# Projection rows prepared three tiles ahead, with the norm's weight and shift applied as columns behind the transpose

**Profiler page.** The page is one execution under the profiler, slowest core; times in us unless marked ns, Lnnn a source line. Parts: engine busy times, 40 slices in busy tenths (PEclk is TensorE's granted clock), DMA queues, the critical chain, the costliest instruction groups (busy, mean ns, idle before and its releaser), DMA issues.

```text
span 2374.8 us, 35408 instructions; the slowest of 8 cores (2359.7 to 2374.8 us)
## 1 busy us (share of the span) xinstructions
PE 1850.2 (78%) x12884; PEld 1098.5 (46%) x12884; DVE 996.5 (42%) x1143; ACT 1124.5 (47%) x1183; POOL 613.8 (26%) x555
## 2 busy tenths in 40 slices
PE   5577867777786688788888888788668888887799
PEld 2234534444453566666666666533323333333344
DVE  0233333333332535446354333166645555555222
ACT  1243433444342578677677787623235545544000
POOL 1456665666564200000000000045520000000000
PEclk8789988989997899999999999889878888888799
DMA  9823323323323313213211105134362222221533
GB/s 230 144 91 89 95 80 94 106 81 98 103 85 104 101 23 99 85 37 112 79 52 41 41 1 94 32 116 148 126 86 27 27 27 27 27 22 14 120 107 107
DMA packets 149747, 188.76 MB, mean 79 GB/s; under 512 B 57718, under 2 KB 119542, under 8 KB 146828
## 3 DMA queue, kind: packets, MB, share of 16 engines
q1 hardware_dynamic: 90412, 156.49, 22.0%
q0 software_dynamic: 59168, 30.02, 10.4%
HBM read 172.35 MB, written 44.12 MB: 91 GB/s over the span
## 4 chain that ended last, share of the span: by engine, by line
PE 42%; ACT 18%; issue 14%; DVE 10%; POOL 10%; DMA 4%; ACTq 0%; SPq 0%; DVEq 0%; POOLq 0%
ACT arena L987 11%; PE psum L1470 9%; PE psum L923 8%; PE psum L1483 6%; PE psum L899 6%; POOL arena L694 6%; PE psum L433 4%; POOL arena L701 3%; PE psum L1301 3%; DVE arena L1527 2%; DVE arena L1529 2%; PE psum L404 2%; ACT arena L1504 2%; DVE arena L624 2%; ACT arena L501 1%
## 5 line engine op out<-in xcount | busy, mean ns | idle before, releaser
L987 ACT ACTIVATE arena<-psum 128x1536 bf16<-128x1536 f32 x392 | 549.5, 1441 | 180.2 <-PE psum L899 125.2
L923 PE MATMUL psum<-arena 128*128 128x256 bf16 x2304 | 322.2, 277 | 113.9 <-ACT arena L987 113.6
L1470 PE MATMUL psum<-arena 128*128 128x512 bf16 x1408 | 369.3, 429 | 0.0
L433 PE MATMUL psum<-arena 128*128 128x512 bf16 x1312 | 336.2, 417 | 1.4 <-DVE arena L635 1.4
L899 PE MATMUL psum<-arena 96*128 96x256 bf16 x2304 | 324.3, 278 | 9.8 <-DVE arena L1035 6.9
L923 PEld LDWEIGHTS psum<-arena 128*128 128x128 bf16 x2304 | 205.9, 98 | 203.6 <-issue 168.1
L899 PEld LDWEIGHTS psum<-arena 96*128 96x128 bf16 x2304 | 226.4, 99 | 47.8 <-issue 15.8
L1470 PEld LDWEIGHTS psum<-arena 128*128 128x128 bf16 x1408 | 149.2, 108 | 199.4 <-issue 76.4
L433 PEld LDWEIGHTS psum<-arena 128*128 128x128 bf16 x1312 | 137.1, 107 | 172.5 <-issue 57.1
L624 DVE TENSOR_REDUCE arena<-arena 128x8 f32<-128x512 f32 x82 | 56.1, 684 | 309.5 <-ACT arena L521 309.4
L404 PE MATMUL psum<-arena 128*128 128x128 bf16 x528 | 48.8, 247 | 176.0 <-POOL arena L694 176.0
(11 more groups left out here) (145 smaller groups left out, 2190.3 us busy)
## 6 DMA issues: line engine op xcount, KB each, us to landing
arena<-xw SPq DMA_DIRECT2D x80, 512.0 KB, 4.3
arena<-ada_w SPq DMA_DIRECT2D x32, 512.0 KB, 3.7
arena<-wup POOLq DMA_DIRECT2D x44, 256.0 KB, 5.2
arena<-ada_w SPq DMA_DIRECT2D x8, 1024.0 KB, 16.0
arena<-w_in POOLq DMA_DIRECT2D x8, 1024.0 KB, 49.3
VS<-arena SPq DMA_DIRECT2D x16, 512.0 KB, 3.5
KS<-arena SPq DMA_DIRECT2D x16, 512.0 KB, 3.3
SGS<-arena SPq DMA_DIRECT2D x8, 1024.0 KB, 6.7
```

What stands on the lines that cost most here:

```text
L433: mm = e.matmul(bank(zb), lhsT=hv[:, k, :], rhs=W[:, k, col:col + 512], start=k == 0, stop=k == 7)
L923: mm = e.matmul(bank(out_bank(slot), 256), lhsT=Vaug[hb_][:, 2 * n + ktl, :], rhs=PT[n_e % 3][:, 2 * i + ktl, :], start=first and ktl == 0 ...
L987: e.activation(out=pf[:, 0:n], in_=psum[:, it["sp"] * 1536:it["sp"] * 1536 + n], func=AF.Exp).then_inc(ex_s, 1)
L1470: mm = e.matmul(bank(j % 6), lhsT=W[:, k, which * 128:(which + 1) * 128], rhs=h2T[:, k, c * 512:(c + 1) * 512], start=k == 0, stop=k == 7)
```

**Timings so far.**

| what | value |
|---|---|
| median of 3 runs | 2442.38 us (2374.66 to 2447.71) |
| the profiled execution, own time | 2376.31 us |
| its span, slowest core | 2374.8 us |
| spans of the 8 cores | 2359.7 to 2374.8 us |
| granted TensorE clock, core by core | 0.903 to 0.910 |
| busy: TensorE, weight loads | 1850.2 us (78%), 1098.5 us (46%) |
| busy: ScalarE, VectorE, GpSimd | 1124.5 us (47%), 996.5 us (42%), 613.8 us (26%) |
| chain that ended last, by engine | PE 42%, ACT 18%, issue 14%, DVE 10%, POOL 10%, DMA 4% |

**Reference program.**

```python
h = rms_norm(x, norm1_g[l]) * (1 + scale1) + shift1       # scale1, shift1: columns of silu(c) @ ada_w + ada_b
z = h @ w_in[l]
q, k, v, p, g_attn, g_pool = jnp.split(z, split_at, axis=-1)
q = rms_norm(heads(q), q_norm_g[l]);  k = rms_norm(heads(k), k_norm_g[l])
attn = moba_attention(q, k, heads(v), rel_bias)
...                                                        # pooling branch, gates, w_out
h2 = rms_norm(x, norm2_g[l]) * (1 + scale2) + shift2       # then the channel sub-layer
```

**Patch.** The modulation's first 2048 columns (shift1, scale1) are no longer 64 matmuls with a broadcast of c, read from PSUM as rows copied to all partitions. VectorE sums `ada_w` times c over eight loads into one accumulator, and 16 matmuls with a column of ones give the sums as columns: 16 of them, one per 128 channels. All eight loads have a buffer of their own. The rows are only scaled by their root (`hb`, straight from x). The weight `G1c` and the shift `mod1c` are applied per channel, in eight instructions of VectorE, when the transposes leave PSUM. v is copied by ScalarE instead of VectorE, GpSimd's shift is gone, and scaling runs three tiles ahead instead of two, with four x buffers and three of `hb` and of `knp`. The transposes of k come two tiles behind their projection instead of one, at most one pair of gates follows a tile instead of two, and the loads of Wqp and Wg wait for the modulation's sum.

```diff
-            gate_step.append(waiting[:2])
-            waiting = waiting[2:]
+            gate_step.append(waiting[:1])
+            waiting = waiting[1:]
...
         def tensor_mod(e):
-            e.wait_ge(cbc_s, 1)
-            for kt in range(8):
-                e.wait_ge(adaw_in[kt % 4], 16 * (kt // 4 + 1))
-                for c in range(4):
-                    mm = e.matmul(bank(c), lhsT=cbc[:, kt, :], rhs=adaw[kt % 4][:, c * 512:(c + 1) * 512], start=kt == 0, stop=False)
-                mm.then_inc(modmm_s, 1)
...
+            e.wait_ge(mod0_s, 8)
+            for ct in range(16):
+                mm = e.matmul(bank(5, 1, off=ct), lhsT=aacc0[:, ct * 128:(ct + 1) * 128], rhs=onesm[:, 0:1], start=True, stop=True)
+            mm.then_inc(modmm_s, 1)
...
         def tensor_projections(e):
             tensor_tr_h(e, 0)
-            e.wait_ge(Wkv_in[0], 16)
-            e.wait_ge(Wkv_in[1], 16)
-            for pos in range(NPOS + 1):
+            tensor_mod(e)
+            for pos in range(NPOS + 2):
...
-                    if order[pos - 1] < 64:
-                        tensor_tr_kq(e, "k", pos - 1)
+                if pos >= 2 and order[pos - 2] < 64:
+                    tensor_tr_kq(e, "k", pos - 2)
...
+        def scalar_v(e, pos):
...
+            e.copy(Vst[gv].rearrange("p h (t d) -> p h t d", d=64)[:, :, tlv, :],
+                   bank(RING[gi % 4]).rearrange("p (h d) -> p h d", d=64)).then_inc(v_s, 1)
...
         def scalar_projections(e):
...
-                    scalar_hT(e, pos + 1)
-                if pos + 3 < NPOS:
-                    scalar_xsq(e, pos + 3)
+                if pos + 4 < NPOS:
+                    scalar_xsq(e, pos + 4)
...
         def vector_mod(e):
...
+            for kt in range(8):
+                e.wait_ge(adaw_in[kt], 16)
+                if kt == 0:
+                    e.tensor_scalar(out=aacc0, in0=adaw[0], scalar1=cact[:, 0:1], scalar2=None, op0=ALU.mult).then_inc(mod0_s, 1)
+                else:
+                    e.wait_ge(mod0_s, kt)
+                    e.scalar_tensor_tensor(out=aacc0, in0=adaw[kt], scalar=cact[:, kt:kt + 1], in1=aacc0, op0=ALU.mult, op1=ALU.add).then_inc(mod0_s, 1)
...
         def vector_xscale(e, pos):
-            if pos >= 2:
-                e.wait_ge(hb_s, pos - 1)
-            e.scalar_tensor_tensor(out=tmp[pos % 2], in0=xt[pos % 3], scalar=sm[:, 2:3], in1=G1rep, op0=ALU.mult, op1=ALU.mult).then_inc(tmp_s, 1)
+            if pos >= 3:
+                e.wait_ge(tr_s, pos - 2)
+            e.tensor_scalar(out=hb[pos % 3], in0=xt[pos % 4], scalar1=sm[:, 2:3], scalar2=None, op0=ALU.mult).then_inc(hb_s, 1)
+
+        def vector_hT(e, pos):
...
+            for k in range(8):
+                v = e.tensor_scalar(out=dst[:, k, :], in0=bank16(tr_bank(pos))[:, k * 128:(k + 1) * 128], scalar1=G1c[:, k:k + 1], scalar2=mod1c[:, k:k + 1],
+                                    op0=ALU.mult, op1=ALU.add)
+            v.then_inc(hT_s, 1)
...
         def vector_projections(e):
+            vector_hT(e, 0)
+            for pos in range(NPOS + 1):
+                if pos >= 1:
+                    if has_q(pos - 1):
+                        vector_nmul(e, "q", pos - 1)
+                    else:
+                        vector_nmul(e, "k", pos - 1)
+                if pos + 1 < NPOS:
+                    vector_hT(e, pos + 1)
+                if pos + 3 < NPOS:
+                    vector_xscale(e, pos + 3)
...
                     vector_nsum(e, "k", pos)
-                if pos + 2 < NPOS:
-                    vector_xscale(e, pos + 2)
-                if wt < 64:
-                    vector_v(e, pos)
-                    vector_nmul(e, "k", pos)
-                if own(wt) or wt >= 64:
+                    if has_q(pos):
+                        vector_nmul(e, "k", pos)
+                if has_q(pos):
                     vector_nsum(e, "q", pos)
-                    vector_nmul(e, "q", pos)
...
         def gpsimd_mod(e):
+            for pos in range(4):
+                gpsimd_xrs(e, pos)
+            e.wait_ge(mod0_s, 8)
             e.dma_start(out=Wqp[:, :, 0:512], in_=win_v[:, :, 0:512]).then_inc(Wqp_in[0], 16)
             e.dma_start(out=Wqp[:, :, 512:1024], in_=win_v[:, :, 1536:2048]).then_inc(Wqp_in[1], 16)
-            e.wait_ge(modmm_s, 8)
-            e.wait_ge(ident_s, 1)
...
-        def gpsimd_hb(e, pos):
-            e.wait_ge(tmp_s, pos + 1)
-            if pos >= 2:
-                e.wait_ge(tr_s, pos - 1)
-            e.tensor_tensor(out=hb[pos % 2], in0=tmp[pos % 2], in1=shift1rep, op=ALU.add).then_inc(hb_s, 1)
```

More of the change, by code:

```diff
@@ L112, in build_nc @@
         cact = G([8], F32)
+        ada1c = G([16], F32)
+        g1c = G([8], F32)
+        mod1c = G([16], F32)
+        G1c = G([8], F32)
         GM = Alloc(2.5, 26.5)
         gate2rep = GM([1024], F32)
-        shift1rep = GM([1024], F32)
-        G1rep = GM([1024], F32)
+        GM([2048], F32)
         gate1rep = GM([1024], F32)
@@ L126, in build_nc @@
         Wkv = T0([8, 1024], BF16)
-        xt = [T0([1024], F32) for _ in range(3)]
-        tmp = [T0([1024], F32) for _ in range(2)]
-        hb = [T0([1024], BF16) for _ in range(2)]
+        xt = [T0([1024], F32) for _ in range(4)]
+        hb = [T0([1024], BF16) for _ in range(3)]
         hTs = [T0([8, 128], BF16) for _ in range(2)]
-        knp = [T0([512], BF16) for _ in range(2)]
+        knp = [T0([512], BF16) for _ in range(3)]
         sq = [T0([512], F32) for _ in range(2)]
@@ L137, in build_nc @@
         T1a = Alloc(129, 184)
-        adawB = [T1a([2048], F32) for _ in range(2)]
-        identf = T1a([128], F32)
+        adaw = [T1a([2048], F32) for _ in range(6)]
         T1 = Alloc(129, 184)
@@ L154, in build_nc @@
         TA = Alloc(184.5, 206)
-        adawA = [TA([2048], F32) for _ in range(2)]
-        cbc = TA([8, 128], F32)
-        adaw = [adawA[0], adawB[0], adawA[1], adawB[1]]
+        adaw += [TA([2048], F32) for _ in range(2)]
+        identf = TA([128], F32)
         TK = Alloc(205, 206)
@@ L296, in build_nc @@
         ct_no = {}
[L297 to L304, removed]
+        for pos in range(NPOS + 2):
+            if pos >= 2 and order[pos - 2] < 64:
+                ct_no["k", pos - 2] = len(ct_no)
+            if 1 <= pos <= NPOS and (own(order[pos - 1]) or order[pos - 1] >= 64):
+                ct_no["q", pos - 1] = len(ct_no)
+        cT_in, g1c_in, ada1c_in, gk_in, gq_in, hflag_in = (sem(n) for n in ("cT_in", "g1c_in", "ada1c_in", "gk_in", "gq_in", "hflag_in"))
+        adaw_in = [sem("adaw_in%d" % i) for i in range(8)]
         Wkv_in = [sem("Wkv_in%d" % i) for i in range(2)]
@@ L307, in build_nc @@
         Wg_in = [sem("Wg_in%d" % i) for i in range(4)]
[L308 to L312, removed]
+        xt_in = [sem("xt_in%d" % i) for i in range(4)]
+        const_s, idsel_s, ident_s, cact_s = (sem(n) for n in ("const", "idsel", "ident", "cact"))
+        mod0_s, modmm_s, mod1_s, gq_s = (sem(n) for n in ("mod_acc", "mod_mm", "mod_cols", "gq"))
+        xsq_s, xrs0_s, xrs_s, hb_s, tr_s, hT_s, hTh_s = (
+            sem(n) for n in ("x_sq", "x_rs0", "x_rs", "x_scaled", "h_tr", "hT_done", "hTh_done"))
         mm_s, ctmm_s, ct_s = (sem(n) for n in ("proj_mm", "kq_tr", "kq_copied"))
@@ L324, in hT_of, with sync_x @@
             return hTg[(wt // 8) % 2][:, :, (wt % 8 - 6) * 128:(wt % 8 - 5) * 128]
+        has_q = lambda pos: own(order[pos]) or order[pos] >= 64
+        tr_bank = lambda pos: 0 if pos % 2 == 0 else 7
+        def sync_x(e, pos):
+            wt = order[pos]
+            if pos >= 4:
+                e.wait_ge(hb_s, pos - 3)
+            e.dma_start(out=xt[pos % 4], in_=xw_v[wt] if wt < 64 else xh_d[wt - 64]).then_inc(xt_in[pos % 4], 16)
         def sync_proj(e):
@@ L329, in sync_proj @@
             for kt in range(8):
-                if kt >= 4:
-                    e.wait_ge(modmm_s, kt - 3)
-                e.dma_start(out=adaw[kt % 4], in_=adaw_v[kt, :, 0:2048]).then_inc(adaw_in[kt % 4], 16)
+                e.dma_start(out=adaw[kt], in_=adaw_v[kt, :, 0:2048]).then_inc(adaw_in[kt], 16)
                 if kt == 1:
-                    e.dma_start(out=g1r, in_=g1rep_d).then_inc(g1r_in, 16)
+                    e.dma_start(out=g1c, in_=g1c_d).then_inc(g1c_in, 16)
+                    e.dma_start(out=ada1c, in_=ada1c_d).then_inc(ada1c_in, 16)
                     e.dma_start(out=gkcol, in_=gkcol_d).then_inc(gk_in, 16)
@@ L337, in sync_proj @@
                     e.dma_start(out=hflag, in_=hflag_d).then_inc(hflag_in, 16)
[L338 to L343, removed]
+                if kt >= 4:
+                    sync_x(e, kt - 4)
+            for pos in range(4, 7):
+                sync_x(e, pos)
+            for pos in range(NPOS + 3):
+                if pos + 7 < NPOS:
+                    sync_x(e, pos + 7)
                 if pos == 2:
-                    e.wait_ge(modrow_s, 2)
+                    e.wait_ge(mod0_s, 8)
+                    e.wait_ge(ident_s, 1)
```

(130 more changed lines are left out.)

50 lines of the change are left out of this document (18 added, 32 removed).

**After the run.** Faster: a run takes 7.1% less time than it did.

| | before | after |
|---|---|---|
| median | 2409.74 us (2374.66 to 2447.71, 4 runs) | 2207.65 us (2204.12 to 2211.46, 4 runs) |
| profiled execution, own time and span | 2376.31 us, 2374.8 us | 2209.83 us, 2208.3 us |
| first projection matmul | 74.1 us | 64.2 us |
| last projection matmul | 748.2 us | 579.9 us |
| first exponential of attention | 793.5 us | 627.7 us |

In some executions one die is granted a lower clock and takes some per cent longer; ratios are of the undisturbed executions alone, so the 2409.74 us does not enter them. The ratio is 0.9292, with a 95% interval of 0.9261 to 0.9324: 7% faster. The spans differ by 166.5 us (2374.8 - 2208.3), and attention starts 165.8 us earlier (793.5 - 627.7): all of the gain lies ahead of attention. The slices of the page after, 55.2 us each, answer to those shown of before; the projections now end in the eleventh.

What follows compares the result with a forecast made beforehand. A loop of hand-overs, not an engine, was taken to bound the kernel; 91 + 20 + 10 = 121 us, less some 6 for collisions, gave 115 us off 2376.31 us: 2261 us, 8 in 10 between 2225 and 2320.

Steps and rivals of the forecast that it cites:

- The chain of waits that it named: Projection tiles before attention: matmuls, square, sum, GpSimd's root, then its 2.34 us shift releasing the transposes; 11.55 us per tile.
- the steady periods: Seven periods of eight tiles behind the first, ahead of attention: 13 us less each, 91 us together.
- the first period: First eight-tile period, 51.00 us busy in 81: 10 us less, as DMA for Wqp and Wg now competes there.
- the removal of the 2.34 us shift and the 1276 ns product: Row preparation: GpSimd's shift and its VectorE partner go; with rows scaled three tiles ahead, TensorE should find its transposes ready.
- The period, forecast at 68 us: Eight projection tiles: TensorE's 61 us plus some hand-overs, 68 us instead of 81, 13 us less.
- TensorE's 61 us as the floor: Eight-tile period: TensorE's 61.27 us busy of 81 was expected to remain, plus some hand-overs.
- The 11.55 us tile that the forecast read: Chain of waits before the change, from one tile's projection at 478.84 to the next at 490.39 us.
- The start, forecast at 20 us: First 84 us, before any projection: moving Wqp behind the modulation brings the first projection forward by some 20 us.
- The rival of the prediction: Projection loop: VectorE's queue keeps it near 81 us, clock 0.79 adds 10 us per period, about 2450 us; slower 0.02.

**Why the prediction was right in direction and too small in size.**

The direction was right, the size was not: 115 us of gain were forecast and 2261 us, within 2225 to 2320 us; the kernel took 2207.65 us, below that range. The chain of waits that it named was the right one. The step that failed is the size of its terms: the steady periods gave 119.6 us where 91 were forecast, the first period 31.9 where 10 were, because TensorE's busy time was taken as fixed and because the waits of the first period were priced too low.

**The main cause of the gain is the lead of the row preparation; nothing else in the change is needed for it.** In the kernel before, GpSimd's shift of the row two tiles on stood in its list behind the root of the tile in work, and the transposes waited for it, 18.6 us in a period of 81 us. With rows prepared one tile earlier and everything else left as it was, shift on GpSimd included, the kernel took 2209.91 us against 2378.32 us (ratio 0.9299, the full change 0.9292), and that wait fell to 1.0 us. The full change without the lead took 2301.34 us. The prediction named this chain rightly, but gave the gain first to the removal of the 2.34 us shift and the 1276 ns product. That order of causes failed as well: a GpSimd pass put back at the new place cost 12 us in the one execution that can be compared (2220.0 us) and 1.1 us of the period. GpSimd's time was dear for where it stood in the list, not for its length.

**The rest of the change and the lead do not add up.** Without the lead the rest saves 77 us (2378.32 - 2301.34), the lead alone saves 168 (2378.32 - 2209.91), both together 168 (7.08% of 2375.9 us, the mean of the undisturbed executions before). They shorten the same loop. With gates in pairs on both sides, the whole change took 2203.2 us and the lead alone 2209.91 us: once the transposes wait for nothing, the rest is worth some 7 us, which is not clear of noise: the intervals of the two ratios overlap (0.9181 to 0.9312 and 0.9277 to 0.9321).

**The period, forecast at 68 us, became 65.7 us,** and 59.8 us in the one from the eleventh tile's transposes on (125.5 to 185.3 us), where no sigmoid of a gate had a store to wait for yet. The forecast took TensorE's 61 us as the floor and added hand-overs. That floor was no constant: part of it were matmuls at the slower of TensorE's two levels (1.2 and 2.4 GHz), which followed the waits. In the steady period before, TensorE waited 5.30 us ahead of the transposes at 477.83 us, and then eight matmuls of 512 columns took 3.43 us (429 ns each); behind a wait of 1.81 us at 468.14 us it did 16 of them in 3.62 us (226 ns each). With the wait gone TensorE was busy 57.0 and 57.7 us per period at a granted clock of 0.95, and 56.2 us at 1.00 with gates in pairs, against 61.27 us at 0.92. The 11.55 us tile that the forecast read is one of the slow ones; most plain tiles before took 9.69 us. What paced the kernel after was then the loop of VectorE and GpSimd, 6.29 us per plain tile (5.97 in others), and once in a period the store of the gates. Over the seven periods behind the first, the halo tiles included, 91 us were forecast; from the transposes of the eleventh tile to those of the last, the time fell from 557.8 us (174.4 to 732.2) to 438.2 us (125.5 to 563.7), by 119.6 us.

The timeline before, then its chain of waits (start, duration, what ran; in brackets the wait ahead):

```profile
468.14 0.61 PE L404 MATMUL psum<-arena 128*128 128x128 bf16 x8 [1.81 <-POOL arena L694]
468.59 3.62 PE L433 MATMUL psum<-arena 128*128 128x512 bf16 x16
...
477.83 1.01 PE L404 MATMUL psum<-arena 128*128 128x128 bf16 x8 [5.30 <-POOL arena L694]
```

```profile
478.84 3.43 PE psum L433 x8
```

**The first period was, by ratio, the term most under its size.** Forecast: 10 us less, for loads of weights that compete. Measured from the transposes of the third tile to those of the eleventh: 87.4 us before (87.0 to 174.4), 55.5 us after (70.0 to 125.5), 32 us less. Before, TensorE waited 33.5 us for GpSimd's shift in this period, against 18.6 in a steady one. It stood still 7.53 us ahead of the third tile's transposes and then worked at the slower of its two levels: the timeline before shows the first line below, the chain of waits before the second, the timeline after the third (start, duration, what ran; in brackets the wait ahead).

```profile
86.98 1.01 PE L404 MATMUL psum<-arena 128*128 128x128 bf16 x8 [7.53 <-POOL arena L694]
```

```profile
87.99 3.39 PE psum L433 x8
```

```profile
70.48 3.62 PE L431 MATMUL psum<-arena 128*128 128x512 bf16 x16
```

Eight matmuls took 3.39 us, 424 ns each, against 16 in 3.62 us, 226 ns each. The granted clock of that period was 0.82 before (87.0 to 174.4 us) and 0.97 after (70.0 to 125.5 us). The Trainium skill, "TensorE: Matmul & The Clock Gate", under "Wait — 56ns, not 53.3ns?", gives 426.7 and 215.7 ns from one matmul of 512 columns to the next at 1.2 and 2.4 GHz; the trace agrees with the first, and the second comes to 226 ns because the 3.62 us hold the whole record of the last one (379 ns in the median). So a wait of that length cost twice: as a wait, and as matmuls at half speed inside the loop. The forecast left the second out, here and in the steady periods.

**The start, forecast at 20 us, gave 10 to the first projection matmul, and 17 to the third tile's transposes.** The prediction took 84 us to pass before any projection; in fact the first projection matmul of the kernel before came at 74.1 us, and only the third tile at 87.0 us. After the change the first comes at 64.2 us and the third tile at 70.0. So the measured terms are 17.0 + 31.9 + 119.6, less 2.7 us between the last transposes and attention: the 165.8 us by which attention starts earlier.

**What the rest of the change earned at the start it gave back later.** With the lead alone the first projection matmul comes at 76.8 us, 12.6 us later than in the full change, and the last at 584.2 us, 4.3 us later; its period is 62.4 us against 65.7. In the full change the gates, spread at one pair per tile, meet the store of the slot before: 51.0 us of ScalarE's time in five waits (180 to 574 us), 33.2 us of TensorE's behind them. With pairs the period is 62.3 us; single gates on the lead alone brought the period from 62.4 to 67.8 us and the time from 2209.91 to 2227.99 us. Putting the pairs back into the full change started attention 9.5 us earlier but moved its time only from 2207.65 to 2203.2 us: behind the start of attention that run took 5 us more, and why is not settled.

**The rival of the prediction,** that VectorE's longer queue would hold the loop at 81 us and bring the clock down to 0.79, did not come: VectorE is in the loop now, but the loop is 6.29 us per tile, the period 65.7, and the granted clock was 0.95 in the steady periods. With the copy of v put back on VectorE, 39.2 us busy in place of 34.4, a core whose clock was not lowered still kept 65.2 us per period.

**What to carry to other kernels.**

When a chain of waits runs through an engine that is busy half the time, look at what stands ahead of the instruction in that engine's list before taking work off it: here one tile of lead, two buffers more, was worth as much as a rewrite of the modulation, the norm and the evictions. A forecast by terms should ask of each stretch at which level of its clock TensorE's busy time was taken: here 61 us of it became 57 when the waits went. And spreading work evenly over a period removes the pause in which its store drained; look for that store behind the next period's first write.

**What the runs showed of the hardware.**

Of GpSimd: its scaling of 128x8 values took 1087 ns in the median before (196 at the least), and 196 ns in all 82 cases after. In the timeline before, the long ones run beside VectorE's product of two arrays of 1024 (423.81 for 1.09 us beside 423.57 for 1.28 us), the short one at 419.40 us does not. The Trainium skill, "GPSIMD Engine Reference", "1. Specifications", says that its SBUF interfaces are shared with VectorE, with contention from instructions with two SBUF inputs; the trace agrees.

Of the clock: with the lead alone TensorE was busy 68.08 of 70 us from 130 to 200 us at a granted clock of 0.82, and a tile with gates took 9.3 to 9.5 us there; later, at 1.00, 7.7 to 8.0 us. In the run with v on VectorE cores 0 and 2 of one die showed 1.00 and 0.82 in the same stretch of their own spans. On core 3 matmuls of 512 columns came 0.26 us apart there (16 in 4.37 us), between the two levels. The Trainium skill, "TensorE: Matmul & The Clock Gate", "Seeing it yourself", names a state of 13/16 (0.8125) that takes a whole die; the value agrees, and that one core of the die had it while another had not does not. Cores 2 and 3 showed 0.82 and 0.79 from 255 to 345 and 345 to 430 us, core 0 never less than 0.92 in the stretches read from 65 to 575 us; so it is not a matter of spans that start a little apart.
